# Rebuilding the dense front part of a decoder block ahead of its 32-expert mixture: load layout, packed head pairs, moved bias work, router product from the raw sum

### Which function is being tuned?

```
h    = rms_norm(x)                        # 256 x 1024
q, kv, nsa_gate, pool_in, q_mem, merge_gate = split(h @ w_in)     # 1024 x 4888
o_nsa  = g0 * compressed(q, k_cmp, v_cmp)           # 8 heads of 64, 2 kv groups
       + g1 * causal(rope(q), rope(k_sel), v_sel)   # 4 blocks of 64, 8 may be chosen: all are
       + g2 * causal(rope(q), rope(k_win), v_win)   # window 512 > 256 tokens
o_pool = four causal means of width 2, 4, 8, 16, each times a 64 x 64 matrix
o_mem  = softmax(q_mem @ k_mem.T / 8) @ v_mem       # 4 heads, from rms_norm(mem) @ w_mem_kv
merged = sum over the 3 branches of sigmoid(merge_gate_b) * (o_b @ w_up_b)
x      = x + merged @ w_out
h2     = rms_norm(x);  logits = h2 @ w_router + b_router          # 32 experts, top 4, softmax
x      = x + sum_e combine[:, e] * (swiglu(h2 @ w_gate_up[e] + b_gate_up[e]) @ w_down[e] + b_down[e])
out    = rms_norm(x)
```

### What does the change do?

- The query weights are loaded like the others, one 1 MB transfer per chunk, and TensorE picks the head columns in 64-column halves; before, each chunk was eight transfers that reordered heads on the way. The constants are split: the identity goes first on ScalarE's queue, small ones and the rotary and pooling tables later on GpSimd's. The memory rows are loaded later.
- The selected and windowed values are two products, the second with the 24 gate columns.
- Two heads (one of each group, or two of the memory) make one unit: 10 units instead of 20, their scores on row halves and their values on column halves; the causal mask is added once for both query tiles. The first two units' scores come ahead of the compressed branch.
- The compressed scores of all heads are one job in one bank instead of four, with a block-diagonal key tile. Merge gates are 12 jobs of two blocks, two of them between the compressed scores and the units.
- The bias split into three bfloat16 parts moves from GpSimd to VectorE and is spread to its rows by 12 transfers.
- The output product waits block by block. Its raw sum, times the norm gain, is transposed and multiplied by the router weights in four column groups; the reciprocal deviation is applied to the logits and in the one-hot matrix. The table and count are shortened, and the combine weights are computed after the first gather is prepared.

```diff
-            sp.dma_start(cst[:, :], ins["consts"][:, 0:NF]).then_inc(s_const, 16)
...
-                elif w == "q":
-                    for k in range(4):
-                        for g in range(GROUPS):
-                            dst = raw[:, s, k].rearrange("p (h g d) -> p h g d", h=4, g=GROUPS)[:, :, g]
...
-                            sp.dma_start(dst, src).then_inc(raw_landed[s], 16)
...
-                            m = pe.matmul(o[:, j * T:(j + 1) * T], cols((2 * n + j) * P)(w, k % 4), xT[:, k, :],
-                                          start=(k == 0), stop=(k == KD - 1), skip_group_check=True)
+                            for g in range(GROUPS):
+                                c = HD * (4 * g + 2 * n + j)
+                                m = pe.matmul(o[HD * g:HD * (g + 1), j * T:(j + 1) * T], w[:, k % 4, c:c + HD], xT[:, k, :],
+                                              start=(k == 0), stop=(k == KD - 1), skip_group_check=True)
...
+                    for t in range(NT):
+                        at, n = t * P, (t + 1) * P
+                        for i in range(2):
+                            rows = slice(HD * i, HD * (i + 1))
+                            pe.matmul(o[i][:, at:at + n], qrot[rows, h, t * P:(t + 1) * P], krot[rows, v, 0:n],
+                                      start=(t == 0), stop=False, skip_group_check=True)
+                    for i in range(2):
+                        diagonal = o[i].rearrange("p (a n) -> p a n", a=2)[:, :, 0:P]
+                        m = pe.matmul(diagonal, b_ident, const("b_causal").unsqueeze(1).to_broadcast([P, 2, P]),
+                                      start=False, stop=True, skip_group_check=True)
+                        m.then_inc(full_of(f"S{u}{i}"), 1)
+
+            scores(0)
+            scores(1)
...
+            o = start(pe, "cs")
+            for t in range(NT):
+                for h in range(4):
+                    pe.matmul(o[:, P * t + 32 * h:P * t + 32 * h + 32], qraw[:, h, t * P:(t + 1) * P], kc[:, :],
+                              start=(t == h == 0), stop=False, skip_group_check=True)
...
+            for j in range(EARLY):
+                project_gate(j)
...
-            pe.wait_ge(s_cp, 1)
-            o = start(pe, "ct")
...
             for u in range(NU):
                 if u + 2 < NU:
                     scores(u + 2)
-                turn(u)
-                for j in fillers(u):
-
-                    project(f"mg{j}", [(f"mg{j // 4}", cols((j % 4) * P))])
                 if u:
                     values(u - 1)
+                turn(u)
+                if u == 0:
+                    pe.wait_ge(s_cp, 1)
...
+                project_gate(EARLY + u)
             values(NU - 1)
...
+            product(0, range(KD))
+            product(1, range(KD))
+            turn_sum(0, 0)
+            product(2, range(KD))
+            turn_sum(0, 1)
             pe.wait_ge(s_rt, 32)
...
+            part_logits(0, 0)
+            product(3, range(0, 3))
+            part_logits(0, 1)
+            turn_sum(1, 0)
+            product(3, range(3, 6))
+            logits(0)
+            product(3, range(6, KD))
+            turn_sum(1, 1)
+            part_logits(1, 0)
+            part_logits(1, 1)
+            logits(1)
```

More of the change, by code:

```diff
@@ L562, in _ @@
                                       start=(k == 0), stop=(k == KD - 1), skip_group_check=True)
-            m.then_inc(full_of("vsw"), 1)
+                m.then_inc(full_of(name), 1)
             transposes("mT", mem_sb, s_xn, NT)
[L565 to L570, removed]
@@ L581, in _ @@
+            scores(0)
+            scores(1)
+            o = start(pe, "hid")
+            pe.wait_ge(s_cmp, 16 * 6)
+            pe.wait_ge(s_blk, 4)
+            for l in range(HALF):
+                for i in range(2):
+                    m = pe.matmul(o[HD * i:HD * (i + 1), 0:GROUPS * NC], w1[:, i, l, :],
                                   blk[:, i, l].rearrange("p g n -> p (g n)"),
@@ L622, in _ @@
             taken(pe, "kcvc")
-            pe.wait_ge(s_cb, 1)
+            o = start(pe, "cs")
             for t in range(NT):
[L625 to L632, removed]
-                                      start=False, stop=True, skip_group_check=True)
-                    m.then_inc(full_of(name), 1)
@@ new lines, in _ @@
+                for h in range(4):
+                    pe.matmul(o[:, P * t + 32 * h:P * t + 32 * h + 32], qraw[:, h, t * P:(t + 1) * P], kc[:, :],
+                              start=(t == h == 0), stop=False, skip_group_check=True)
+            for t in range(NT):
+                m = pe.matmul(o[:, P * t:P * (t + 1)].rearrange("p (h n) -> p h n", h=HEADS)[:, :, 0:NC], b_ident,
+                              const("b_cmp")[:, t * NC:(t + 1) * NC].unsqueeze(1).to_broadcast([P, HEADS, NC]),
+                              start=False, stop=True, skip_group_check=True)
@@ L671, in values @@
                 name = f"o{pair_of(u)}"
-                rows = slice(64 * (h % 2), 64 * (h % 2) + 64)
-                if h % 2 == 0 and v == 0:
-                    start(pe, name)
-                o = ps[:, JOBS[name][0], :]
-                if kind == "nsa" and v == 0:
-                    if u == 0:
-                        taken(pe, "ct")
-                    q = slice(CP * (h % 4), CP * (h % 4) + CP)
-                    pe.matmul(o[rows, 0:T], vc[q, 64 * (h // 4):64 * (h // 4) + 64], pcT[q, h // 4, :],
-                              start=True, stop=False, skip_group_check=True)
@@ L682, in values @@
-                taken(pe, f"T{u}")
-                pt = ptb[:, u % 2, :]
+                o = place(name) if v else start(pe, name)
+                rows = [slice(HD * i, HD * (i + 1)) for i in range(2)]
+                for i in range(2):
+                    taken(pe, f"T{u}{i}")
                 if kind == "nsa":
                     if u == 0:
-                        taken(pe, "vsw")
-                    g = h // 4
-                    pe.matmul(o[rows, 0:T], vnat[:, 0, v, 64 * g:64 * g + 64], pt[:, 0:T],
-                              start=False, stop=False, skip_group_check=True)
-                    m = pe.matmul(o[rows, P:T], vnat[:, 1, v, 64 * g:64 * g + 64], pt[:, T:T + P],
-                                  start=False, stop=(v == 1), skip_group_check=True)
-                    last = h % 2 == 1 and v == 1
+                        taken(pe, "vs")
+                        taken(pe, "vw")
+                    for i in range(2):
+                        pe.matmul(o[rows[i], 0:T], vnat[:, 0, v, HD * i:HD * (i + 1)], ptb[:, i, 0:T],
+                                  start=(v == 0), stop=False, skip_group_check=True)
+                    for i in range(2):
+                        m = pe.matmul(o[rows[i], P:T], vnat[:, 1, v, HD * i:HD * (i + 1)], ptb[:, i, T:T + P],
+                                      start=False, stop=False, skip_group_check=True)
+                    if v == 0:
+                        m.then_inc(s_val, 1)
+                    else:
+                        m.then_inc(s_val, 1)
+                        if h == 0:
+                            taken(pe, "ct")
+                        q = slice(HD * (h % 2), HD * (h % 2) + HD)
+                        m = pe.matmul(o[:, 0:T], vc[q, :], pcT[q, h // 2, :], start=False, stop=True, skip_group_check=True)
+                        m.then_inc(full_of(name), 1)
@@ L778, in _, with add_x, product @@
-            pe.wait_ge(s_sel, 1)
-            o = start(pe, "cs")
+            def add_x(b):
+                o = start(pe, f"acc{b}")
+                pe.matmul(o[:, :], ident, x_sb[:, b // 2, 512 * (b % 2):512 * (b % 2) + 512], start=True, stop=False,
+                          skip_group_check=True)
+            def product(b, blocks):
+                t, half = b // 2, b % 2
+                o = ps[:, JOBS[f"acc{b}"][0], :]
+                for k in blocks:
+                    pe.wait_ge(s_mrg, k // 2 + 1)
+                    m = pe.matmul(o[:, :], merged[:, k, t * P:(t + 1) * P], arrived(pe, "out", 2 * half + k // 4)[:, k % 4, :],
+                                  start=False, stop=(k == KD - 1), skip_group_check=True)
+                if KD - 1 in blocks:
+                    m.then_inc(full_of(f"acc{b}"), 1)
@@ new lines, in turn_sum, with part_logits @@
+            def turn_sum(t, half):
+                pe.wait_ge(s_h2, 2 * t + half + 1)
+                o = start(pe, f"hT{t}{half}")
+                for kk in range(4):
+                    k = 4 * half + kk
+                    m = pe.transpose(o[:, kk * P:(kk + 1) * P], h2[:, t, k * P:(k + 1) * P], ident)
+                m.then_inc(full_of(f"hT{t}{half}"), 1)
+            def part_logits(t, half):
+                o = ps[:, JOBS[f"lp{t}"][0], :] if half else start(pe, f"lp{t}")
+                taken(pe, f"hT{t}{half}")
+                for c in range(4):
+                    k = 4 * half + c
```

(127 more changed lines are left out.)

539 lines of the change are left out of this document (255 added, 284 removed).

### What did one profiled run look like?

The page is one execution under the profiler, slowest core; times in us unless marked ns, Lnnn a source line. Parts: engine busy times, 40 slices in busy tenths (PEclk is TensorE's granted clock), DMA queues, the critical chain, the costliest instruction groups (busy, mean ns, idle before and its releaser), DMA issues.

```text
span 1271.4 us, 13610 instructions
## 1 busy us (share of the span) xinstructions
PE 1171.6 (92%) x5480; PEld 527.0 (41%) x5480; DVE 280.8 (22%) x607; ACT 188.7 (15%) x399; POOL 50.2 (4%) x60
## 2 busy tenths in 40 slices
PE   6995999999799999999999999999899999999996
PEld 5884777784433333333333333323233333333331
DVE  2127565551411211111111111111111111111111
ACT  4201222200111111111111111111111111111111
POOL 3227000000000000000000000000000000000000
PEclk9895999999799999999999999999999999999999
DMA  9433242355399999999999999999999999999995
GB/s 262 173 136 112 79 186 70 129 198 207 141 401 428 428 429 429 428 429 429 428 428 427 428 429 428 428 429 428 429 428 428 429 429 428 428 428 427 428 428 212
DMA packets 53135, 440.95 MB, mean 347 GB/s; under 512 B 12434, under 2 KB 13572, under 8 KB 28436
## 3 DMA queue, kind: packets, MB, share of 16 engines
q1 hardware_dynamic: 51904, 437.01, 83.1%
q0 software_dynamic: 976, 3.01, 1.0%
q10 hardware_dynamic: 228, 0.55, 0.1%
HBM read 439.51 MB, written 1.05 MB: 347 GB/s over the span
## 4 chain that ended last, share of the span: by engine, by line
PE 58%; DMA 31%; DVE 7%; ACT 1%; SPq 1%; issue 1%; DVEq 0%; ACTq 0%
PE ps L801 33%; DMA ring<-in_w_gate_up 30%; PE ps L510 9%; PE ps L735 2%; PE ps L760 2%; DVE a_sb L1271 2%; PE ps L822 2%; DMA raw<-in_w_in 2%; DVE g_sb L1267 1%; DVE g_sb L1263 1%; PE ps L853 1%; PE ps L654 1%; ACT s_sb L1027 1%; PE ps L815 1%; SPq L460 1%
## 5 line engine op out<-in xcount | busy, mean ns | idle before, releaser
L801 PE MATMUL ps<-ring,xe 128*64 128x512 f32 x2048 | 454.0, 594 | 40.3 <-DMA ring<-in_w_gate_up 40.3
L801 PEld LDWEIGHTS ps<-ring,xe 128*64 128x64 f32 x2048 | 143.8, 137 | 332.3 <-issue 243.4
L801 PE MATMUL ps<-ring,aT 128*64 128x512 f32 x1024 | 226.8, 595 | 0.0
L1263 DVE TENSOR_SCALAR g_sb<-ps 128x512 f32<-128x512 f32 x32 | 22.1, 692 | 770.4 <-PE ps L801 770.4
L801 PEld LDWEIGHTS ps<-ring,aT 128*64 128x64 f32 x1024 | 70.7, 137 | 133.9 <-issue 133.1
L510 PE MATMUL ps<-bufB,raw 128*128 128x256 f32 x512 | 118.5, 389 | 4.8 <-DMA raw<-in_w_in 4.8
L510 PEld LDWEIGHTS ps<-bufB,raw 128*128 128x128 f32 x512 | 98.4, 196 | 18.7 <-DMA raw<-in_w_in 5.2
L1027 ACT ACTIVATE s_sb<-g_sb 128x512 f32<-128x512 f32 x32 | 20.1, 629 | 502.0 <-DVE g_sb L1263 502.0
L822 PE MATMUL ps<-y_sb,scat 64*128 64x512 f32 x264 | 74.2, 640 | 0.7 <-ACT y_sb L1037 0.7
L801 PE MATMUL ps<-bufB,onehot 128*64 128x512 f32 x256 | 62.0, 606 | 1.2 <-DVE onehot L1245 1.2
L1037 ACT ACTIVATE y_sb<-ps 128x512 f32<-128x512 f32 x32 | 19.1, 597 | 206.8 <-PE ps L801 206.8
(11 more groups left out here) (221 smaller groups left out, 740.8 us busy)
## 6 DMA issues: line engine op xcount, KB each, us to landing
ring<-in_w_gate_up SPq DMA_DIRECT2D x128, 2048.0 KB, 31.0
ring<-in_w_down SPq DMA_DIRECT2D x64, 2048.0 KB, 35.3
raw<-in_w_in SPq DMA_DIRECT2D x16, 1024.0 KB, 7.6
raw<-in_w_out SPq DMA_DIRECT2D x4, 1024.0 KB, 5.1
raw<-in_w_in SPq DMA_DIRECT2D x16, 128.0 KB, 3.7
raw<-in_w_mem_kv SPq DMA_DIRECT2D x2, 1024.0 KB, 6.8
raw<-in_w_up_nsa SPq DMA_DIRECT2D x2, 1024.0 KB, 5.1
raw<-in_w_in SPq DMA_DIRECT2D x2, 560.0 KB, 20.8
```

What stands on the lines that cost most here:

```text
L801: m = pe.matmul(ps[SLOTS * h:SLOTS * (h + 1), bank, :], lhs, rhs[:, 512 * h:512 * (h + 1)], start=start, stop=True, skip_group_check=True)
L1263: dve.tensor_scalar(g_sb[:, :], ps[:, GATE_BANK, :], LIMIT, None, ALU.min).then_inc(e_g, 1)
```

### How long did it take before?

| | |
|---|---|
| profiled execution, device time | 1274.47 us |
| its span in the trace | 1271.4 us |
| mean granted TensorE clock | 0.977 |
| PE busy | 1171.6 us (92%) |
| DVE busy | 280.8 us (22%) |
| ACT busy | 188.7 us (15%) |
| POOL busy | 50.2 us (4%) |
| DMA | 440.95 MB, mean 347 GB/s |

### What did the forecast say?

Expert loop bound by its DMA feed, kept at 926 us; before it, TensorE's order and waits. Savings of 7 + 4 + 6 + 19 + 17 + 7 + 1 = 61 us gave 1213 us, range 1198 to 1231.

### What happened to the run time?

Change in run time: -5.8%.

Four runs of the changed kernel have a median of 1198.46 us (1195.22 to 1201.15), beside 1274.55 us for the kernel before: a ratio of 0.942, with a 95% interval from 0.9394 to 0.9445. It is faster by 76 us. The forecast was 1213 us in a range from 1198 to 1231, so the time lies at the fast edge of the range.

A forecast was written before the change was run, and what follows sets the result against it.

The forecast's parts named there:

- The dense part moves the end one for one: Before the expert loop: whatever the dense part saves moves the loop's start and end equally, if the ring is full by then.
- The expert loop keeps its 926 us: From 345.58 us on: fed at 418 GB/s with DMA engines 0.98 busy, code and bytes unchanged, so 926 us stays.
- First loads, 7 us: First projections, waiting for a transfer of 19.29 us on the chain: contiguous loads should give back about 7 us.
- Gate columns and the compressed hidden product, 4 us: Dense part: merging the gate columns and halving the compressed hidden product should save 4 us.
- Compressed scores, 6 of 7.17 us: Dense part: the compressed scores, taking 7.17 us, become one small job, saving 6 us.
- The wait of 22.94 us, of which 19 should go: Behind the compressed scores, TensorE mostly idle: earlier unit scores and two gate products in between should remove 19 us.
- Packing, 17 of 52 us: Unit loop: packing pairs saves 17 of 52 us of scores, transposes and values; transposes are not halved.
- Tail, 7 us, and block-wise waits, 1 us: Last output product to expert loop, 21.09 us: shorter router chain saves 7 us, block-wise waits 1 us.
- VectorE may hold TensorE up in the packed loop: Unit loop of about 118 us: VectorE's 79.26 us plus the bias split may delay TensorE; the forecast was rounded down.

### Why was the prediction right in direction and low in size?

The main cause of the gain is in the stretch from the end of the compressed scores to the end of the unit loop. It took 158.3 us before: 22.94 in which VectorE worked on the compressed softmax and the first units while TensorE was idle for 14.77, and 135.32 of unit loop. It takes 111.9 us after, which is 46.4 of the 77.2 us by which the span fell. It has three parts. First, GpSimd's split of the bias no longer blocks VectorE: with the split alone left out of the kernel before, the stretch fell from 22.94 to 7.91 us, TensorE was idle for none of it, and the kernel took 1260.18 us beside 1270.08. Second, the 7.91 us that are left, TensorE's own scores and transposes at a clock of 0.50, became 2.8 us of work (with one head more) at a clock of 1.00 at other places, and the new order keeps TensorE from waiting there: with the old order put back into the changed kernel, TensorE was idle for 3.64 us and the first expert started 8.7 us later. Third, the two heads of a pair use the two halves of the array at the same time: with the heads kept apart, so that the mask, values and transposes of one stand between the halves, the changed kernel's loop took 130.12 instead of 111.88 us and the kernel 1214.62 instead of 1198.46 us. That is 18.2 of the 23.4 us that the loop lost. Of the other 5.2 us, 2.1 are its first transposes and gate product, which ran in part at the low clock before; the rest (fewer masks, fewer products for the compressed values, the scores of 12 heads in the loop instead of 13) was not measured apart.

- **The dense part moves the end one for one.** Nearly right. The first expert starts 72.2 us earlier (345.58 to 273.42), and the span is 77.2 us shorter; in the experiments, later starts by 8.7, 8.4 and 17.9 us came with spans longer by 10.1, 8.7 and 19.8. With the split left out of the kernel before, a start earlier by 14.6 us gave a span shorter by 11.4.
- **The expert loop keeps its 926 us, as its code and bytes do not change.** This step failed. The loop took 920.8 us, and TensorE's wait for gate and up weights fell from 40.3 to 32.6 us, while its busy time rose by 2.6. The loads ran at 431 instead of 428 GB/s between 400 and 1100 us. All four variants of the changed kernel showed 431 and loops of 921.1 to 922.7 us; both variants of the kernel before showed 428 and 926.0 to 929.0. Moving the ring by 32 bytes and loading the queries contiguously in the kernel before left it at 428. The loop's code is not wholly the same either: VectorE's one-hot step also multiplies by the reciprocal deviation, 313 ns instead of 253, and ScalarE no longer loads an activation table again in the loop, as it did seven times before. The cause stays open.
- **First loads, 7 us.** The size was near, at 7.7, but only 5.3 of it is an earlier start of the second projections. The other 2.4 is the projections themselves, which took 14.71 us at a granted clock of 0.84 and take 12.35 at 1.00. With contiguous query loads in the kernel before, and 32 unused bytes ahead of the ring, both came back: the second projections started at 30.82 instead of 34.63 us and took 12.35. The changed kernel started them at 29.33 and three of its variants at 29.6 to 31.2, so no clear share is left for the constants and memory rows that moved behind them; that was not run alone.
- **Gate columns and the compressed hidden product, 4 us.** Near: 4.8, of which 2.9 for the columns and 1.9 for the product.
- **Compressed scores, 6 of 7.17 us.** Too small, because the stage was read too short: these scores took 9.35 us before and take 1.98, 7.4 less. Their first part ran at the full clock and the rest at a granted clock of 0.50, so 2.4 us of the gain are the clock.
- **The wait of 22.94 us, of which 19 should go.** All of it went, but the reading was wrong, and that the total came near is in part luck. I took 21.87 us of busy VectorE for its own work, which other work of TensorE had to cover. With GpSimd's split left out VectorE was busy for 4.88 us and the stretch was 15.0 us shorter, with the order unchanged: a tensor_scalar on 16 elements took 3.56 us with GpSimd's subtraction beside it and 0.17 without. The Trainium skill, "SBUF — State Buffer", section "Who interferes with whom", says that VectorE and GpSimd share one pair of memory ports, that the instruction which takes it first holds it until it ends while the other engine stands, and that a reduction on Trainium2 never contends for it. The traces agree: the reduction stayed at 0.40 us in both.
- **Packing, 17 of 52 us.** The mechanism was right and the size too small: the loop lost 23.4 us, 18.2 of which came back with the heads kept apart. Scores halve almost wholly (0.85 us for both heads instead of 0.85 for each) and so do the causal values, the cost of transposes for a pair fell as well (two lots of 0.48 us apart, 0.81 together), though the forecast had left them as they were, and the mask needs one instruction a head instead of two. The Trainium skill, "TensorE: Matmul & The Clock Gate", section "Part 3: Packing small matmuls — row/col tiling", says that matmuls in separate row or column groups of the array run concurrently. Here the trace agrees as long as the two heads' matmuls stand next to each other.
- **Tail, 7 us, and block-wise waits, 1 us.** Near: 6.1 and 2.1, and TensorE's granted clock in the tail was 0.77 after 0.68.
- **VectorE may hold TensorE up in the packed loop.** It did not. It was busy 66.2 of 111.9 us, and TensorE was busy in the whole window.

The terms summed to 61 us. The shortfall of 16 is 6.4 for the packing, 5.0 for the expert loop, 3.9 for the wait, 1.4 for the compressed scores, 1.1 for the output product, 0.8 for the small products and 0.7 for the first loads, less 2.4 for the first two pairs' scores, which now stand ahead of the compressed ones and had no term, and 0.9 for the tail.

### What carries over to other kernels?

Where an engine is busy without a pause but a tiny instruction takes microseconds, look at the other engines' timeline in the same window before planning work to cover it: here a 0.17 us step took 3.56 us because GpSimd was at work, and taking GpSimd's work away shortened the stretch by 15 us with no reordering. Put half-array matmuls of independent heads next to each other with nothing else in between; their order among themselves mattered nothing, but the mask, the values and the transposes between them cost 18 us over ten pairs.

### What did the runs show of the hardware that was not expected?

Eight score instructions took 0.86 us whether the row halves alternated or came in two groups of four, and 1.70 us when a mask and other work stood between the groups.

The steady rate of the same 2 MB loads was 428 GB/s in three kernels with the old dense part and 431 GB/s in five with the new one, and the expert loops of the five were 3 to 5 us shorter than the kernel before's. Neither the ring's address modulo 64 bytes nor the shape of the query loads decided it; larger steps of the address were not tried. One more thing differs between the three and the five and was not tried either. In the loop of the three, ScalarE loads an activation table again every four experts or so:

```profile
L1027 ACT ACT_TABLE_LOAD x7 | 9.0, 1283 | 0.5 <-issue 0.4
```

The five have none of these. One such load, at 454.22 us, was over 13 us before the sigmoid at 468.50 us that needs it, so ScalarE's time alone does not explain the difference.

A delay of VectorE by GpSimd reaches TensorE late: with the split back, the compressed softmax was over before it began, and the 8.4 us came mostly from one scaling of 6.53 instead of 1.01 us, a sigmoid's first step of 1.57 instead of 0.43 us and the steps behind them.
